# Order of sums, splits and weight loads in a Strassen-Winograd feed-forward product on one core of Trainium2

## The diff under test

Four edits: LEAD grows by n // 8 instead of n // 3 (same cap); the loads behind pair 0 (`load_pair(1)`) go behind the store of a21-a11 of pair 0 instead of a11+a22, while later pairs keep their place; u2 is made by a function `second_sum(p)`, called for pair 0 right after `t_sums(4)`, ahead of three t splits, `take_low(7)` and the loop; and for later pairs it is called ahead of the two operand sums of the pair before, not behind them. The waits of u2 are the same ones. ScalarE's loop follows the new LEAD as well.

```diff
@@ -1953,7 +1953,7 @@
         def LEAD(q):
 
             n = q - EARLY + 1
-            return min(9 + n + n // 3, q + 9)
+            return min(9 + n + n // 8, q + 9)
@@ -2051,7 +2051,7 @@
                     store_operand(p, name)
-                    if name == "a11+a22" and p + 1 < NP:
+                    if name == ("a21-a11" if p == 0 else "a11+a22") and p + 1 < NP:
                         load_pair(p + 1)
@@ -2424,7 +2424,17 @@
             other_sums(0)
             split(8)
+            def second_sum(p):
+                dve.wait_ge(made, AT[p, P6] + 1)
+                dve.wait_ge(p1_taken, p + 1)
+                if p:
+                    dve.wait_ge(c12_sum, p)
+                else:
+                    dve.wait_ge(t_low, T_DONE[3])
+                dve.tensor_tensor(u2, p1_of(p), b(p, 2)[:], ALU.add).then_inc(u2_made, 1)
+
             t_sums(4)
+            second_sum(0)
             t_split(4, 45)
@@ -2435,17 +2445,13 @@
                 if i in (P1, P2, P5):
                     return
-                dve.wait_ge(made, q + 1)
                 if i == P6:
                     if p:
+                        second_sum(p)
                         operand_sum(p - 1, "-a21-a22")
                         operand_sum(p - 1, "a21-a11")
-                    dve.wait_ge(p1_taken, p + 1)
-                    if p:
-                        dve.wait_ge(c12_sum, p)
-                    else:
-                        dve.wait_ge(t_low, T_DONE[3])
-                    dve.tensor_tensor(u2, p1_of(p), b(p, 2)[:], ALU.add).then_inc(u2_made, 1)
+                    return
+                dve.wait_ge(made, q + 1)
                 if i == P7:
```

## What the kernel has to compute

```python
x = x + rmsnorm(mixed, post_mix_g[l])
h = rmsnorm(x, pre_ffn_g[l])
ff = jnp.square(jax.nn.relu(h @ w_ff1[l])) @ w_ff2[l]   # 1024x1024 @ 1024x4096, then @ 4096x1024
x = x + rmsnorm(ff, post_ffn_g[l])
```

## Where the time went without the edit

| | us |
|---|---|
| runs: median (lowest to highest, 3 runs) | 1413.45 (1412.45 to 1420.64) |
| profiled execution | 1413.65 |
| its span, first to last instruction | 1411.9 |
| TensorE busy | 1351.2 |
| VectorE busy | 873.1 |
| ScalarE busy | 677.2 |
| mean granted TensorE clock | 0.991 |

### Profiler output for the unedited kernel

The page is one execution under the profiler, slowest core; times in us unless marked ns, Lnnn a source line. Parts: engine busy times, 40 slices in busy tenths (PEclk is TensorE's granted clock), DMA queues, the critical chain, the costliest instruction groups (busy, mean ns, idle before and its releaser), DMA issues.

```text
span 1411.9 us, 27701 instructions
## 1 busy us (share of the span) xinstructions
PE 1351.2 (96%) x11020; PEld 1058.7 (75%) x11020; DVE 873.1 (62%) x1347; ACT 677.2 (48%) x1250; POOL 323.4 (23%) x434
## 2 busy tenths in 40 slices
PE   7999989999999999898999889999999999999997
PEld 5878767877777665655578778888888888888886
DVE  6335351475853475577376887776676657668866
ACT  5532331252523487978464645445444434345541
POOL 6666544633332042345203200000000000000000
PEclk9999999999999899999999999999999999999999
DMA  6554333523325430403253255444445855787952
GB/s 199 150 162 131 106 89 84 141 92 78 97 72 125 132 77 3 91 3 116 71 195 110 85 177 164 157 149 139 149 134 176 284 200 180 250 277 246 301 194 109
DMA packets 191546, 201.07 MB, mean 142 GB/s; under 512 B 36669, under 2 KB 127994, under 8 KB 191418
## 3 DMA queue, kind: packets, MB, share of 16 engines
q1 hardware_dynamic: 145132, 169.47, 38.2%
q10 hardware_dynamic: 46286, 29.84, 7.5%
HBM read 145.06 MB, written 54.20 MB: 141 GB/s over the span
## 4 chain that ended last, share of the span: by engine, by line
PE 45%; DVE 3%; DMA 1%; issue 1%; ACT 1%; SPq 0%; DVEq 0%; ACTq 0%
PE all_ps_b L2684 20%; PE all_ps_b L2675 19%; PE all_ps_b L1674 4%; DMA pl_slot<-in_w_out 1%; PE all_ps_b L2631 1%; DMA second_operands<-pl_hL 0%; DVE pl_hH L2525 0%; DVE pl_hL L2525 0%; DVE ro_wo L2339 0%; SPq L2011 0%; DVE ro_slot L2335 0%; ACT pl_hL L2252 0%; DVE ro_hT L2335 0%; DVE pl_xt L2359 0%; DVE pl_y L2318 0%
## 5 line engine op out<-in xcount | busy, mean ns | idle before, releaser
L485 POOL TENSOR_TENSOR fr_wL<-fr_raw,fr_wH 128x256 fp32r<-128x256 f32 (+1 forms) x208 | 162.8, 813 | 76.2 <-PE fr_ps_F L1283 53.5
L1283 PE MATMUL fr_ps_F<-fr_hL,fr_wH 128*128 128x512 f32 (+1 forms) x416 | 168.8, 406 | 2.9 <-DVE fr_hL L810 2.4
L1283 PE MATMUL fr_ps_F<-fr_hH,fr_wH 128*128 128x512 f32 (+1 forms) x416 | 166.6, 400 | 0.0
L1283 PE MATMUL fr_ps_F<-fr_hH,fr_wL 128*128 128x512 f32 (+1 forms) x416 | 112.3, 398 | 0.3 <-POOL fr_wL L485 0.3
L1283 PEld LDWEIGHTS fr_ps_F<-fr_hL,fr_wH 128*128 128x128 f32 (+1 forms) x416 | 76.9, 185 | 22.8 <-issue 3.1
L1283 PEld LDWEIGHTS fr_ps_F<-fr_hH,fr_wL 128*128 128x128 f32 (+1 forms) x416 | 75.2, 185 | 20.1 <-issue 1.5
L1283 PEld LDWEIGHTS fr_ps_F<-fr_hH,fr_wH 128*128 128x128 f32 (+1 forms) x416 | 77.0, 185 | 17.6 <-issue 1.3
L2675 PE MATMUL all_ps_b<-ro_hH,ro_slot 128*128 128x512 f32 x272 | 88.0, 390 | 1.1 <-ACT pl_raw L2150 0.8
L479 POOL CAST fr_wH<-fr_raw 128x1024 fp32r<-128x1024 f32 (+1 forms) x42 | 47.4, 1129 | 160.3 <-PE fr_ps_F L1283 137.8
L2684 PE MATMUL all_ps_b<-ro_hH 128*128 128x512 f32 x312 | 75.9, 389 | 0.0
L2684 PE MATMUL all_ps_b<-ro_y 128*128 128x512 f32 x300 | 72.7, 389 | 0.5 <-DVE ro_y L2503 0.5
(11 more groups left out here) (483 smaller groups left out, 3106.3 us busy)
## 6 DMA issues: line engine op xcount, KB each, us to landing
pl_slot<-in_w_ff SPq DMA_DIRECT2D x88, 256.0 KB, 4.6
pl_slot<-second_operands SPq DMA_DIRECT2D x75, 256.0 KB, 3.8
fr_raw<-in_w_in ACTq DMA_DIRECT2D x37, 512.0 KB, 4.2
second_operands<-pl_hL SPq DMA_DIRECT2D x64, 256.0 KB, 2.0
pl_hT<-in_w_ff SPq DMA_DIRECT2D x44, 256.0 KB, 4.5
projected<-fr_stage ACTq DMA_DIRECT2D x39, 256.0 KB, 4.4
pl_hT<-second_operands SPq DMA_DIRECT2D x37, 256.0 KB, 3.6
pl_xt<-in_w_ff SPq DMA_DIRECT2D x16, 512.0 KB, 5.5
```

The lines of the kernel that those rows point to most:

```text
L485: m = pool.tensor_tensor(wL[b][:, k:k + 2, 0:wd], raw[b][:, k:k + 2, 0:wd], wH[b][:, k:k + 2, 0:wd].bitcast(F32), ALU.subtract)
L1283: m = pe.matmul(F[b][0:wd, :], w[b][:, k, 0:wd], a[:, k, :], start=(at_ == 0), stop=(at_ == len(passes) - 1))
```

## On the chip

The kernel now needs 0.63% less time.

| | before | after |
|---|---|---|
| runs: median (lowest to highest) | 1414.49 us (1412.45 to 1420.64, 7 runs) | 1407.34 us (1405.28 to 1409.29, 7 runs) |
| profiled execution | 1413.65 us | 1406.32 us |
| its span | 1411.9 us | 1404.6 us |

The ratio is 0.9937, 95% interval 0.9922 to 0.9951: faster by 0.63%, 8.9 us, where 8.1 were forecast. The interval in us is 6.9 to 11.0. The two medians of the table differ by 7.15 us (0.9949), which lies inside it: the runs can't tell 7 us from 9. The traces measure more sharply than the runs, so most of what follows is read from one stretch: from the start of P6 of pair 0 to the start of P3 of pair 2. It was 848.00 - 801.14 = 46.86 us and is 840.61 - 801.62 = 38.99 us, 7.87 less.

What follows compares the result with a forecast made beforehand. TensorE, busy 96%, was taken as the bound, with VectorE nearly so from 801 to 841 us. Of 8.8 us that could go, less 0.7 for a new gap, 8.1 gave 1405.5 us; range 1403.5 to 1410.5.

Steps and rivals of the forecast that it cites:

- (a): u2 of pair 0 ahead of the last t splits: TensorE's gap before P7(0) goes, 2.34 us.
- (b): LEAD by n // 8: 8 instructions of 0.60 us fewer ahead of u2 of pair 2 on VectorE, together with (c).
- (c): u2 of later pairs ahead of two operand sums of the pair before: 1.3 us earlier for P7.
- (d): Pair 1's loads behind all pair 0's stores in SP's queue: VectorE's 1.32 us wait for a store goes, nothing late.
- The new gap before P3(2): TensorE would wait for c22(2) on VectorE: P3(2) could start at 839.2 and starts at 839.9, 0.7 us.
- the step of 0.72 for a dependent instruction: VectorE walk: 0.72 us start to start where an instruction waits for the one before it, else 0.60.
- The rule weighed in the prediction: Skill's DRAIN section, read as making six VectorE waits free: no new gap, time 0.7 us less; not followed.
- (e): Pair 2's loads hold pair 1's last stores in SP's queue: c21(2) waits some 2.1 us, covered by 4 us.
- (f): TensorE's clock: no gap over 0.7 us left from 801.14 on, so the 1.71 us of slow clock goes.
- Rival 1: VectorE late in pair 2: gap before P7(2) or P3(2) returns with its clock, up to 4.8 us, time 1410.3; 22%.
- rival 2: Only the first gap goes, pair 2's wait moves from u2 to c22 or c21: 1411.1 us; 5%.
- Rival 3: load_pair's wait holds SP and the stores, so c21, u2, c22 come late in pairs 2 to 5: 1424.6 us; 5%.

Runs made afterwards that it cites:

- before_two: The kernel before, unchanged, run once more: 48.55 us from P6(0) to P3(2), whole time 1416.56 us.
- lead_four: The changed kernel with a lead of 9 + n up to q84, the cap of nine only from there: 1406.8 us, ratio 0.9936 to the kernel before.
- before_one: The kernel before, unchanged, run again: 47.10 us from P6(0) to P3(2), whole time 1422.30 us.
- lead_alone: The kernel before with only the smaller lead (n // 8): 1411.37 us, ratio 0.9972; 42.28 us from P6(0) to P3(2).
- u2_in_loop: The changed kernel with u2 of pair 0 back in the loop behind the t splits: 41.46 us from P6(0) to P3(2), against 38.99.
- order_alone: The kernel before with only pair 1's loads moved and later pairs' u2 ahead of the operand sums: 42.92 us from P6(0) to P3(2), against 46.86.
- u2_alone: The kernel before with only u2 of pair 0 ahead of the t splits: 45.63 us from P6(0) to P3(2), against 46.86.
- turn_later: The changed kernel with pair 3's sums and pair 2's loads later, plus the last transposes one product later: 1409.38 us, ratio 0.9951 to the kernel before.

## Review

### Why the prediction was right

By its own steps:

(a) was costed at 2.34 with the t splits' cover, and measured 2.47 by undoing it. P7(0) starts 807.06 - 804.34 = 2.72 us after P5.

(b), (c) and (d) were costed together, by one walk of VectorE's order, and not one by one. That was what made the sum come out: as single terms they give 4.6 (b alone) and 3.9 (c and d alone), or 1.5, 0.5 and 1.0 when undone, and neither set adds up to the 5.4 that they are worth together. The walk's u2(2) was at 832.59, 31.45 us behind the start of P6(0); it was at 833.07 - 801.62 = 31.45.

The new gap before P3(2) was forecast at 0.7 and is 0.91 by starts (834.26 + 5.44 = 839.70, and 840.61). This is the whole miss of 0.2 in the 8.1. The term mis-sized is the step of 0.72 for a dependent instruction. The first sum of pair 3 waits for `low` of the split just before it and started 0.82 after it (835.00, 835.82), and c22(2) started 0.81 after u3(2) (838.96, 839.77); I had 0.72 for both. The two make 0.19 us. The trace before had both steps, 0.82 and 0.81 us, in pair 1, and I took 0.72 from another pair of rows:

```profile
823.24 0.68 DVE L2335 TENSOR_TENSOR ro_slot<-all_sb_masks,ro_slot 128x512 fp32r<-128x512 f32 x1
824.06 0.69 DVE L2318 TENSOR_TENSOR pl_y<-pl_xt 128x512 f32<-128x512 f32 x1
...
827.81 0.68 DVE L2452 TENSOR_TENSOR pl_hH<-pl_p,all_ps_b 128x512 f32<-128x512 f32 x1
828.62 0.69 DVE L2457 TENSOR_TENSOR pl_hL<-pl_hH,all_ps_b 128x512 f32<-128x512 f32 x1
```

So the wait on an engine's own last instruction costs 0.1 or 0.2 us here. In the kernel, the sums that started 0.72 later have that one wait, c22(0) among them (809.98, 810.70 in the changed kernel), and those that started 0.81 or 0.82 later have two other waits ahead of it; no run varies the number of waits alone. The rule weighed in the prediction, of the Trainium skill ("VectorE: DVE Perf Modes", section "The DRAIN you can't avoid"), compares a semaphore after each instruction with one after the last, and no run here leaves semaphores out. It gives no price for an instruction that waits for its forerunner. My reading of it, by which the six waits of the tight run would cost nothing, does not hold in these rows.

(e) c21(2) was to wait 2.1 us for its store and waited 1.91, at no cost: u2(3) and the splits were in time.

(f) The clock stayed at 1.00 from 801 to 1090, and this is worth 1.71 us against the execution shown before. What I did not see is that this term is no constant: the kernel before lost 1.7 us in two executions and twice 1.7 in the third. I took the granted clock of 1.00 behind the gap of 2.34 as a sign that such a gap is safe; before_two shows that it was luck. The 1.71 of the sum came true all the same, as the change leaves no such gap.

Rival 1 (VectorE late in pair 2) and rival 2 (only the first gap goes) are excluded by the trace after, which is one execution. Rival 3's mechanism is there in lead_four and costs less than 1 us.

The forecast of 1405.5 us stood against 1407.34 measured; the profiled executions differ by 7.33 us, 7.87 from the stretch less 0.48 that P6(0) started later in this execution and 0.13 from the rest of the product. That the two profiled executions reached P6(0) within 0.48 us of each other is luck. What lies ahead of the stage varies more than that from run to run: in the three traces of the unchanged kernel its start moved by 8.4 us, while the stretch moved by 1.7.

### What to carry to other kernels

Where one engine's in-order list is nearly full, walk the list with start-to-start times and find the last item in front of what the next engine waits for; parts of a change that act on the same item must be costed in one walk, as their single gains do not add. Running ahead has a price on a full engine: work done sooner than it is wanted stands in front of work that is late. Where an edit gives a few us and what lies ahead of it varies by as much, compare the stretch between two marks in the traces, and not the whole time.

### What the runs showed of the hardware that was not expected

The granted clock fell to its lower level behind some gaps of TensorE and not behind others of the same length. Behind P7(0)'s gap of 2.18 to 2.20 us it fell in one of six executions (before_two; not in before, before_one, lead_alone, u2_in_loop, order_alone). Behind P7(2)'s gap of 2.98 to 3.14 us it fell in four of four, and cost 1.7 us in the three runs of the kernel before and 2.8 in u2_alone (8.28 for 5.44). Behind a gap of 2.98 us at P2(2) in turn_later it did not fall (the row starts inside the gap):

```profile
803.00:812.00 9.00, 7.43 (x33) 6.18 (x34) 8.70 (x15) 7.01 (x13) 0.00 (x0) 1.00 0.15 56
```

So a gap of 2 to 3 us carries a chance of 1.7 us or more on top of its length. The price differs with the moment of the fall: it was 2.8 us in u2_alone, where the clock fell inside the gap. One difference stands beside the case without a fall: TensorE was busy for all of the 20 us from 781 to 801 ahead of turn_later's gap, while ahead of P7(2)'s gap there were shorter ones of 0.66 and 0.29 us in the kernel before. But before_one and before_two had the same gaps ahead of P7(0), and the clock fell in one of them only. What decides it these runs don't show, and it stays open.
